# The first modulation slab loaded by column halves, interleaved with the first key weights and input chunk

## The diff under test

The first slab was loaded in two halves of four weight rows each (each half 8 KB in one piece per partition), and both were waited for by one semaphore. It is now loaded in two halves of 256 columns (each half eight pieces of 1 KB per partition), each with its own semaphore: the first half is all that chunk 0 needs, the second all that chunk 1 needs. The order of the queue becomes half 0, key weights of chunks 0 and 1, input chunk 0, half 1, input chunk 1, and then as before. The warm-up has 30 matmuls in place of 36.

```diff
-WARM_UP = 36
+WARM_UP = 30
...
-            for i in range(2):
-                sp.dma_start(slab[0][:, 4 * i:4 * i + 4, :], a["ada"][0][:, 4 * i:4 * i + 4, :]).then_inc(s["first_in"], 16)
-            for j in range(KD // 2):
-                if j:
-                    load_slab(j)
+            def load_half(k):
+                cols = slice(2 * P * k, 2 * P * (k + 1))
+                sp.dma_start(slab[0][:, :, cols], a["ada"][0][:, :, cols]).then_inc(s["second_in" if k else "first_in"], 16)
+
+            load_half(0)
+            load_key_weights(0)
+            load_x(0)
+            load_half(1)
+            load_x(1)
+            for j in range(1, KD // 2):
+                load_slab(j)
                 load_key_weights(2 * j)
                 load_x(2 * j)
                 load_x(2 * j + 1)
...
             def slab_rows(k):
                 if k < 2:
-                    pe.wait_ge(s["first_in"], 32)
+                    pe.wait_ge(s["second_in" if k else "first_in"], 16)
```

More of the change, by code:

```diff
@@ L292, in modcol @@
             return mod[:, j, i, c:c + 1]
-        names = """c_in vec_in id_in cst_in bf_in xown_in st_in ptab_in blk_in pw_in slab0_in slab1_in first_in  wv0_in wv1_in
+        names = """c_in vec_in id_in cst_in bf_in xown_in st_in ptab_in blk_in pw_in slab0_in slab1_in first_in second_in  wv0_in wv1_in
             wk0_in wk1_in wk2_in wk3_in x0_in x1_in x2_in x3_in x4_in x5_in x6_in x7_in
```

## The computation

```python
mod = (jax.nn.silu(c) @ lp['ada_w'] + lp['ada_b'])[:, None, :]      # ada_w: 1024 x 6144
sh1, sc1, g1, sh2, sc2, g2 = jnp.split(mod, 6, axis=-1)
mix, st = token_mixers(x * (1 + sc1) + sh1, ...)                    # z = h @ w_in; k = z[..., 512:1024], v, q, gates ...
x = layer_norm(ALPHA * x + g1 * mix, lp['ln1_g'], lp['ln1_b'])
h2 = x * (1 + sc2) + sh2
a, b = jnp.split(h2 @ lp['w_gate_up'], 2, axis=-1)
x = layer_norm(ALPHA * x + g2 * ((jax.nn.silu(a) * b) @ lp['w_down']), lp['ln2_g'], lp['ln2_b'])
```

## Baseline

| | us |
|---|---|
| three runs | 440.47, 440.48, 442.94 |
| median | 440.48 |
| the profiled execution: time | 438.76 |
| the profiled execution: span of the slowest core | 436.9 |
| spans of the eight cores | 434.9 to 436.9 |
| TensorE busy (slowest core) | 420.2 (96%) |
| mean granted TensorE clock, by core | 0.995 to 0.998 |

### Profiler output for the unedited kernel

One profiled execution on the slowest core, in us unless ns is written; L12 is line 12 of the kernel. 1 busy time (PEld: TensorE's weight loads), 2 busy tenths in 40 slices (PEclk: granted clock), 3 DMA queues, 4 the chain that ended last, 5 costly groups with the idle time before them and its releaser, 6 DMA issues.

```text
span 436.9 us, 8332 instructions; the slowest of 8 cores (434.9 to 436.9 us)
## 1 busy us (share of the span) xinstructions
PE 420.2 (96%) x3631; PEld 390.5 (89%) x3631; DVE 203.0 (46%) x391; ACT 88.5 (20%) x187; POOL 34.4 (8%) x69
## 2 busy tenths in 40 slices
PE   7799999999999999899999999999999999999992
PEld 7576667999999999789997999998999999999992
DVE  0354569899686661993662554327540000000035
ACT  1233248221117120233014220004000000000004
POOL 1000000000001000813410001104000000000000
PEclk9999999999999999999999999999999999999998
DMA  7999982716956998608999999999955999998001
GB/s 217 293 275 323 275 302 66 231 61 216 300 196 175 333 309 303 228 2 289 317 322 334 325 328 327 343 339 327 325 185 166 313 341 313 355 337 292 1 1 51
DMA packets 16453, 109.70 MB, mean 251 GB/s; under 512 B 3752, under 2 KB 6384, under 8 KB 9760
## 3 DMA queue, kind: packets, MB, share of 16 engines
q1 hardware_dynamic: 14496, 102.77, 72.1%
q0 software_dynamic: 1008, 4.92, 3.4%
q10 hardware_dynamic: 912, 1.47, 1.1%
HBM read 107.37 MB, written 1.75 MB: 250 GB/s over the span
## 4 chain that ended last, share of the span: by engine, by line
PE 86%; DMA 6%; DVE 4%; ACT 2%; issue 1%; SPq 0%; DVEq 0%; ACTq 0%
PE ps L1192 28%; PE ps L1391 15%; PE ps L1162 12%; PE ps L1080 10%; PE ps L1403 8%; DMA hx<-in_x 3%; DMA slot<-in_gu 3%; PE ps L1368 2%; PE ps L1244 2%; PE ps L1067 2%; PE ps L1231 1%; PE ps L1044 1%; PE ps L1335 1%; DVE prob L865 1%; ACT sq L662 1%
## 5 line engine op out<-in xcount | busy, mean ns | idle before, releaser
L1192 PE MATMUL ps<-hown,slot 128*128 128x136 f32 (+2 forms) x704 | 84.9, 280 | 0.0
L1192 PEld LDWEIGHTS ps<-hown,slot 128*128 128x128 f32 x704 | 83.4, 189 | 0.7 <-issue 0.6
L1391 PE MATMUL ps<-h,slot 128*128 128x136 f32 x640 | 76.0, 279 | 0.6 <-DMA slot<-in_gu 0.6
L1391 PEld LDWEIGHTS ps<-h,slot 128*128 128x128 f32 x640 | 74.9, 190 | 1.0 <-DMA slot<-in_gu 0.8
L990 DVE TENSOR_TENSOR ff<-ps,sil 128x272 f32<-128x272 f32 x11 | 4.9, 442 | 94.5 <-PE ps L1391 85.8
L1403 PE MATMUL ps<-ff,slot 128*128 128x136 f32 x352 | 42.6, 279 | 0.0
L1403 PEld LDWEIGHTS ps<-ff,slot 128*128 128x128 f32 x352 | 41.6, 190 | 0.0
L1162 PE MATMUL ps<-wvhi,hhi 128*128 128x260 f32 x128 | 36.8, 287 | 0.0
L771 DVE SCALAR_TENSOR_TENSOR adasum<-slot,ct,adasum 128x512 f32<-128x512 f32 x49 | 36.5, 744 | 0.0
L771 DVE SCALAR_TENSOR_TENSOR slot<-slot,ct 128x512 f32<-128x512 f32 x49 | 36.5, 744 | 0.0
L1162 PE MATMUL ps<-wvhi,hlo 128*128 128x260 f32 x128 | 36.3, 283 | 0.0
(11 more groups left out here) (228 smaller groups left out, 530.8 us busy)
## 6 DMA issues: line engine op xcount, KB each, us to landing
slot<-in_gu SPq DMA_DIRECT2D x11, 2048.0 KB, 19.3
slot<-in_ada SPq DMA_DIRECT2D x8, 2048.0 KB, 11.8
slot<-in_g SPq DMA_DIRECT2D x6, 2048.0 KB, 11.6
slot<-in_dn SPq DMA_DIRECT2D x11, 1024.0 KB, 16.7
slab<-in_ada SPq DMA_DIRECT2D x3, 2048.0 KB, 16.5
slot<-in_cv SPq DMA_DIRECT2D x3, 2048.0 KB, 10.4
slot<-in_br SPq DMA_DIRECT2D x3, 2048.0 KB, 16.0
hx<-in_x SPq DMA_DIRECT2D x8, 516.0 KB, 19.7
```

Source lines behind the costliest of these rows:

```text
L1192: m = mm(o, w[:, k, t * P:(t + 1) * P], x[:, k, :], start=k == 0, stop=k == depth - 1)
L1391: m = mm(ps[:, b, (t % 2) * N:(t % 2 + 1) * N], w[:, k, t * P:(t + 1) * P], h2[:, k, :], start=k == 0, stop=k == KD - 1)
```

## A guess before measuring

The prediction took the kernel to wait for loads where the change acts: key products start 3.2 us earlier, the wait for chunk 2 leaves 0.3 us, so 440.5 - 0.3 = 440.2 us, 8 times in 10 between 437.5 and 441.9.

## On the chip

The kernel now needs 0.57% more time.

The changed kernel took 442.77 us (median of 22 runs), the kernel before 440.48 us: a ratio of 1.0057, 95% interval 1.0044 to 1.0069. It is slower, by 0.57%. In the profiled execution the eight cores' spans are 436.1 to 440.7 us (before: 434.9 to 436.9).

A forecast was written before the change was run, and what follows sets the result against it.

The forecast's parts named there:

- the first key product was forecast for 15.3 us: Start of the key stage: the key products could start near 15.3 us instead of 18.54 us, 3.2 us earlier.
- the end of the shorter warm-up at 11.1 us: Before the first slab product: 30 matmuls take about 8.8 us, so that product starts there instead of at 12.80 us.
- 2.3 us to the modulation: From the first slab product's start to the modulation that follows it: 2.3 us of pure dependence.
- 1.76 us to the product: From the modulation to the first key product: 1.76 us, as in the kernel before.
- near 12.7 us: Landing of input chunk 0, behind 2 MB of transfers instead of 3 MB: some 4 us earlier than about 16.76 us.
- this lead is not kept: At chunk 2, TensorE, 3.2 us ahead, stands still for some 3 us; 0.3 us is left.
- every byte ahead of input chunk 2 is the same, and the queue never runs empty: Load queue up to input chunk 2: the reason given for its landing to stay at 29.5 us.
- The way to slower that was named: From the slab's load to TensorE's new 3 us gap: a slower stream and a lower clock, 442.5 us.
- smaller pieces, 1 us: First slab's load: pieces shrink from 8 KB to 1 KB and the stream falls behind by about 1 us.
- a fall of TensorE's clock in its new gap, 1 us: TensorE's new 3 us gap takes its clock down, for another 1 us.

## Review

### Why the prediction was wrong

The prediction was 440.2 us, a gain of 0.3 us, between 437.5 and 441.9 us. The time came out at 442.77 us, outside the range and on the slower side.

**The main cause.** The first slab's loads became transfers of 1,024 pieces of 1 KB instead of 128 pieces of 8 KB, and the stream of loads falls behind twice. In the first 5 us the cores moved 0.15 MB in the mean instead of 0.82 MB, and from 12 to 16 us they moved 206 GB/s instead of 334 GB/s. At 28 us they are 0.89 MB behind, which at the 289 GB/s that they moved from 5 to 28 us is some 3 us, an estimate. With the halves laid out as single runs of 8 KB, and everything else of the change kept, the kernel took 439.81 us, 0.998 of the kernel before (0.9958 to 1.0003), against 1.0057 for the change as made. With the 1 KB pieces alone, in the old order, the ratio was 1.010 (1.0065 to 1.0136). With the change as made, but each half issued as four transfers of 256 pieces, it was 0.9985 (0.9957 to 1.0013).

**What was right.** The first input chunk did come earlier, and the first key product was forecast for 15.3 us: it started at 15.59 us on core 0 instead of 18.54 us. That the two lie so close is in part luck. The forecast's terms (the end of the shorter warm-up at 11.1 us, 2.3 us to the modulation, 1.76 us to the product) add up to 15.2 us, the chunk landed at 13.8 us and not near 12.7 us, and ScalarE had only 0.52 us to wait for it, because the steps before it ran meanwhile. On core 7 the product started at 18.47 us. It was also right that this lead is not kept. The chunks behind it come from one stream of loads that was just in time before (chunk 2 was taken up within about 0.1 us of its landing), so TensorE, once ahead, stands still until they land. The kernel with 8 KB pieces shows this without the late start: its first key product is at 15.32 us on core 0, it waits for slab 1 (the second slab, for chunks 2 and 3) and chunk 2, and of the 3.2 us about 0.9 us is left at the end (0.2% of 440 us, an interval that reaches zero).

**The step that failed.** The forecast took the stream of loads to keep its timing: "every byte ahead of input chunk 2 is the same, and the queue never runs empty", and so chunk 2 lands at 29.5 us as before. Its sum has no term for a later landing. The bytes are the same, the transfers are not. Chunk 2 was taken up at 31.03 us on core 0, and its product began 1.19 us later than before: the lead of 2.95 us went into waits of 1.67 us for the second half of the first slab, 1.34 us for slab 1 and 0.83 us for chunk 2. In the mean of the cores the first key product is 1.8 us earlier (16.3 against 18.1 us), and a point late in the key stage, the start of the first matmul on `wkraw` and `hown`, is 1.9 us later (71.8 against 69.9 us); for the latest core it is 3.8 us later (74.8 against 71.0 us). The time follows the slowest core.

**The way to slower that was named.** The prediction named this way: smaller pieces, 1 us, and a fall of TensorE's clock in its new gap, 1 us, 442.5 us in all. But neither term stood in the sum, neither price was worked out from a row, and the stated range ended below the price, at 441.9 us. The delay of the stream is larger than 1 us, some 3 us in the mean by the estimate above. The clock did fall, on two cores. On core 5, after 4.13 us of waiting for slab 1, the mean granted clock was 0.75 from 30 to 36 us, with TensorE busy throughout; 6 us times 0.25 is 1.5 us, an estimate of what it cost there. On core 7 it was 0.86 from 12 to 24 us. These are the two slowest cores of the profiled execution (440.7 and 439.6 us); the other six ended at 436.1 to 438.2 us, and before all eight ended at 434.9 to 436.9 us. So the fall of the clock, which followed the waits, is a part of what the slowest core shows. No run takes that part out alone.

**What is not the cause.** Not the shorter warm-up: alone it gave 440.80 us, ratio 0.9998 (0.9977 to 1.0019). Not the new order: with 8 KB pieces it costs nothing. Not the size of the pieces as such: with the same 1 KB pieces in transfers of 256 there is no loss (0.9985), and the stream moves 309 GB/s in the mean of the cores from 12 to 16 us. In this the trace agrees with the Trainium skill, "DMA: Bandwidth & Descriptors", section "Why small descriptors are slow (HBM only)", which calls the joining of small pieces into larger packets worth it only at 256 B or less.

**What stays open.** Why a transfer of 1,024 pieces holds up the stream is not shown. That the DMA engines wait for a long list of pieces to be made ready fits the first 5 us: on core 0 they were busy for 35% of the time (73% before) while work was queued, and the 8 KB load of the condition, on ScalarE's own queue, landed within 1.7 to 2.2 us on the eight cores instead of 6.1 to 8.4 us, so the engines had room. It fits the second slow stretch less well: from 12 to 16 us core 0's engines were busy for 87% of the time and moved 186 GB/s. Nor do the bytes at 5 us set the time: with four transfers per half 0.44 MB had moved and nothing was lost, with 512 pieces of 2 KB per transfer 0.49 MB had moved, but the kernel took 442.92 us (1.0085, 1.0052 to 1.0118), and the two cores of a pair ended 4.4 us apart. What goes with the time is the core that is worst off: by 28 us the core with the fewest bytes had moved 6.34 MB in the changed kernel, 6.46 MB with the 2 KB pieces and 6.08 MB with the 1 KB pieces in the old order, and 6.65 to 6.99 MB in the kernels without a loss. That is one profiled execution of each, so it is a hint and not a law. Why the pairs of the kernel with 2 KB pieces end so far apart was not found.

### What to carry to other kernels

Look at the number of pieces in a transfer before taking a load apart, above all for the first loads of a kernel: a slice by columns turns one run per partition into many. If a part must come first, store it as a run of its own, or issue it as several short transfers; both took the loss away here, and half as many pieces of twice the size did not. And a stream that is just in time gives little for an earlier start: read when the third and fourth load land, not only the first.

### What the runs showed of the hardware that was not expected

- A transfer of 1,024 pieces at the head of the queue: 15 GB/s up to 5 us on core 0, against 218 GB/s with pieces of 8 KB. From 12 to 16 us, while the second such transfer was under way, 186 GB/s against 285. Behind two such transfers the issue itself stands still: 4.45 us for one input chunk, and the second slab issued at 10.09 us instead of 3.36 us. With the same pieces in eight transfers of 256 the second slab was issued nearly as late (9.08 us on core 0), and yet no time was lost.
- The cores of a pair share the rate unevenly. With 2 KB pieces the pairs moved 298 and 204, 208 and 300, 217 and 303, 199 and 295 GB/s between 5 and 12 us; the kernel before moved 235 and 396, 370 and 235, 401 and 229, 379 and 251 GB/s between 24 and 28 us. The Trainium skill, "HBM Reference", section "Specifications (TRN2)", says that the two cores of a domain share its bandwidth; the trace agrees with a sharing in pairs, as the sums of the pairs nearly agree (494 to 520 and 605 to 631 GB/s), but the shares were far from equal. The mean over the runs of the distance in a pair was 0.6 us with the halves in four transfers, 2.6 us in the changed kernel, 4.4 us with 2 KB pieces and 6.2 us with the 1 KB pieces in the old order, and 2.0 and 2.7 us in the kernel before on two occasions.
- With 30 warm-up matmuls in the kernel before, three cores had a mean granted clock of 0.86 between 12 and 24 us in the profiled execution, and yet the ratio was 0.9998.
